# Four transfer buffers in place of two for layer 0's modulation columns beside attention

**Profile.** How to read it: one execution, slowest core, us unless ns; L and a number is a source line. 1 busy time by engine, 2 the same in 40 slices (tenths; PEclk the granted TensorE clock), 3 DMA queues, 4 the chain that set the end, 5 groups by cost and what they waited for, 6 DMA issues and landing times.

```text
span 3228.9 us, 39940 instructions
## 1 busy us (share of the span) xinstructions
PE 3098.0 (96%) x14974; PEld 2494.8 (77%) x14974; DVE 1626.8 (50%) x2738; ACT 1235.4 (38%) x2437; POOL 1367.8 (42%) x1167
## 2 busy tenths in 40 slices
PE   6998899999999999999999999999999999999998
PEld 5676778887766788887878788888887777788886
DVE  7787556623686553224344646554244345565521
ACT  3445332233345432232353534443325434343432
POOL 2340255544431254444432544444454234444443
PEclk9999799999999999999999999999999999999999
DMA  5422346622421132222321122222232111222222
GB/s 215 126 79 98 118 167 243 239 97 75 128 72 33 40 101 97 92 95 88 114 86 40 46 78 80 94 96 96 97 112 95 58 42 53 89 80 97 98 91 73
DMA packets 92976, 316.54 MB, mean 98 GB/s; under 512 B 12016, under 2 KB 12656, under 8 KB 92656
## 3 DMA queue, kind: packets, MB, share of 16 engines
q1 hardware_dynamic: 92784, 313.99, 29.1%
HBM read 301.36 MB, written 2.10 MB: 94 GB/s over the span
## 4 chain that ended last, share of the span: by engine, by line
PE 92%; DVE 4%; issue 2%; DMA 1%; ACT 1%; POOL 0%; SPq 0%; DVEq 0%; ACTq 0%; POOLq 0%
PE bank L199 24%; PE bank L201 24%; PE bank L200 24%; PE bank L1842 3%; PE bank L1800 2%; PE bank L1821 2%; PE bank L494 1%; PE bank L919 1%; PE bank L937 1%; PE bank L939 1%; PE bank L938 1%; PE bank L1081 1%; DMA mod_raw<-in_wmod 1%; PE bank L1905 1%; PE bank L1906 1%
## 5 line engine op out<-in xcount | busy, mean ns | idle before, releaser
L182 POOL TENSOR_TENSOR wl<-raw,wh 128x512 fp32r<-128x512 f32 (+1 forms) x952 | 1246.2, 1313 | 1692.8 <-ACT wh L171 1690.6
L171 ACT ACTIVATE wh<-raw 128x512 fp32r<-128x512 f32 (+1 forms) x952 | 587.3, 623 | 1437.3 <-PE bank L201 1340.5
L199 PE MATMUL bank<-hh,wh 128*128 128x512 f32 x2496 | 1005.7, 403 | 36.9 <-DVE hl L553 24.2
L201 PE MATMUL bank<-hh,wl 128*128 128x512 f32 x2496 | 983.5, 394 | 0.0
L200 PE MATMUL bank<-hl,wh 128*128 128x512 f32 x2496 | 983.3, 394 | 0.0
L199 PEld LDWEIGHTS bank<-hh,wh 128*128 128x128 f32 x2496 | 476.0, 191 | 164.0 <-DVE hl L553 30.6
L201 PEld LDWEIGHTS bank<-hh,wl 128*128 128x128 f32 x2496 | 475.3, 190 | 102.8
L200 PEld LDWEIGHTS bank<-hl,wh 128*128 128x128 f32 x2496 | 476.4, 191 | 95.7 <-issue 0.5
L201 PE MATMUL bank<-hidh,wl 128*128 128x512 f32 x704 | 280.8, 399 | 0.0
L200 PE MATMUL bank<-hidl,wh 128*128 128x512 f32 x704 | 277.4, 394 | 0.0
L199 PE MATMUL bank<-hidh,wh 128*128 128x512 f32 x704 | 276.0, 392 | 0.0
(11 more groups left out here) (389 smaller groups left out, 3959.9 us busy)
## 6 DMA issues: line engine op xcount, KB each, us to landing
raw<-in_w SPq DMA_DIRECT2D x444, 512.0 KB, 3.4
mod_raw2a<-in_wmod SPq DMA_DIRECT2D x28, 512.0 KB, 4.5
mod_raw2b<-in_wmod SPq DMA_DIRECT2D x28, 512.0 KB, 5.0
mod_raw<-in_wmod SPq DMA_DIRECT2D x24, 512.0 KB, 3.6
raw<-in_w SPq DMA_DIRECT2D x32, 384.0 KB, 3.0
first_mods<-in_wmod SPq DMA_DIRECT2D x16, 512.0 KB, 13.8
tmp<-rawb SPq DMA_DIRECT2D x72, 64.0 KB, 2.4
turn<-sine SPq DMA_DIRECT2D x56, 64.0 KB, 2.0
```

Of the source, the lines that this page charges most:

```text
L171: act.activation(self.m.wh[:, t % 2, w_], self.m.raw[:, t % RING, w_], ACT.Copy)\
L182: pool.tensor_tensor(self.m.wl[:, t % 2, w_], self.m.raw[:, t % RING, w_], self.m.wh[:, t % 2, w_].bitcast(F32), ALU.subtract)\
L199: pe.matmul(out, wh, xh, start=start, stop=False)
L201: return pe.matmul(out, wl, xh, start=False, stop=stop)
```

**Old kernel.**

| | us |
|---|---|
| device time, median of 3 runs (lowest to highest) | 3232.46 (3230.28 to 3236.09) |
| the profiled execution: its own time | 3230.66 |
| the profiled execution: span of the trace | 3228.9 |
| TensorE busy | 3098.0 (96%) |
| VectorE busy | 1626.8 (50%) |
| ScalarE busy | 1235.4 (38%) |
| GpSimd busy | 1367.8 (42%) |

**Computes.**

```python
def first_block(x, c, ...):
    c_act = jax.nn.silu(c)
    for l in range(DEPTH):                      # DEPTH = 2, D_MODEL = 1024, SEQ = 512
        mod = c_act @ w_mod[l] + b_mod[l]
        sh_m, sc_m, g_m, sh_f, sc_f, g_f = jnp.split(mod, 6, axis=-1)
        h = rms_norm(x, mix_norm_pre[l]) * (1.0 + sc_m[:, None, :]) + sh_m[:, None, :]
        y = hybrid_mixer(h, positions, ...)     # top-k attention and mLSTM, then @ w_out
        x = x + g_m[:, None, :] * rms_norm(y, mix_norm_post[l])
        h = rms_norm(x, ffn_norm_pre[l]) * (1.0 + sc_f[:, None, :]) + sh_f[:, None, :]
        y = swiglu(h, w_gate_up[l], w_down[l])
        x = x + g_f[:, None, :] * rms_norm(y, ffn_norm_post[l])
    return x
```

**Modification.** The slices go through four buffers: the two in the place of `vm`, and two in the upper half of the region of `y`, whose bytes from 8 KB on held `wt` and `arg` of the mLSTM part, last used before `mout` is complete. Slice n waits for the use of slice n - 4, and each buffer has its own semaphore. The order of the instructions on every engine, the sizes, and the places of `modulate` are the same.

```diff
-    mod_raw = [Arena(nc, vm_at + 4 * D * i, 4 * D)(f"mod_raw1{i}", [P, D]) for i in range(2)]
+    mod_raw = [Arena(nc, at, 4 * D)(f"mod_raw1{i}", [P, D])
+               for i, at in enumerate((vm_at, vm_at + 4 * D, y_at + 8 * D, y_at + 12 * D))]
...
-        mod_in, swapped_in = (mod_in0, mod_in1), (swapped_in0, swapped_in1, swapped_in2)
+        mod_in, swapped_in = (mod_in0, mod_in1, mod_in2, mod_in3), (swapped_in0, swapped_in1, swapped_in2)
...
             for n in range(MODS):
                 if n == 0:
                     sp.wait_ge(mout, MH)
-                if n >= 2:
-                    sp.wait_ge(mod_used, n - 1)
-                sp.dma_start(mod_raw[n % 2][:], a["wmod"][48 * rest_of + MOD_FIRST + n]).then_inc(mod_in[n % 2], 16)
+                if n >= 4:
+                    sp.wait_ge(mod_used, n - 3)
+                sp.dma_start(mod_raw[n % 4][:], a["wmod"][48 * rest_of + MOD_FIRST + n]).then_inc(mod_in[n % 4], 16)
...
             def modulate(n):
                 if n == 0:
                     dve.wait_ge(c_act, 1)
-                dve.wait_ge(mod_in[n % 2], 16 * (n // 2 + 1))
-                raw_, at = mod_raw[n % 2][:], 48 * rest_of + MOD_FIRST + n
+                dve.wait_ge(mod_in[n % 4], 16 * (n // 4 + 1))
+                raw_, at = mod_raw[n % 4][:], 48 * rest_of + MOD_FIRST + n
                 dve.tensor_tensor_reduce(raw_, raw_, cc[:], 1.0, 0.0, ALU.mult, ALU.add,
                                          m.mod[:, at:at + 1]).then_inc(mod_used, 1)
```

More of the change, by code:

```diff
@@ L799, in build @@
         "conv_base", "conv_done", "ones_set", "order", "act_order",
-        "c_in", "c_act", "mod_in0", "mod_in1", "mod_used",
+        "c_in", "c_act", "mod_in0", "mod_in1", "mod_in2", "mod_in3", "mod_used",
         "gate_log", "gate_sums", "m_exp", "wi_turned", "wi_ready", "rows_turned", "cols_ready",
@@ L814, in first_mixer @@
          conv_base, conv_done, ones_set, order, act_order,
-         c_in, c_act, mod_in0, mod_in1, mod_used,
+         c_in, c_act, mod_in0, mod_in1, mod_in2, mod_in3, mod_used,
          gate_log, gate_sums, m_exp, wi_turned, wi_ready, rows_turned, cols_ready,
```

**Forecast.** The prediction took VectorE to bound the last part of layer 0's attention, TensorE the time outside attention. Minus 11.7 us of transfer waits, 2 us put back, makes 9.5 to 10 us less: 3223 us, range 3219 to 3229.

**After the run.** Run time stayed within half a per cent, down by 0.28%.

| | before, us | changed, us |
|---|---|---|
| median (lowest to highest), 19 runs each | 3233.65 (3226.81 to 3241.71) | 3224.51 (3214.95 to 3230.97) |
| profiled execution: its own time | 3230.66 | 3228.50 |
| profiled execution: span | 3228.9 | 3226.8 |

The ratio is 0.9972, 95% interval 0.9965 to 0.9979: 9.1 us less, within 6.8 to 11.3. Where the rest went is part of what follows.

A forecast was written before the change was run, and what follows sets the result against it.

The forecast's parts named there:

- That VectorE's waits for slices lie on the path that sets the end: Layer 0's attention, after 310 us: nine reductions wait for slices on the path setting the end; removing the waits saves 11.7 us.
- That the DMA engines have room: Last 17 us of layer 0's attention: DMA engines are busy only 0.65 of the time, so transfers can start two reductions earlier.
- That 2 us of the 11.7 would come back as other waits: Layer 0's attention: VectorE, no longer held by transfers, meets TensorE and ScalarE, so 2 us of the saving is put back.
- The rival, the clock: 34 us stretch from 366 us: half clock adds 17 us against 9.5 saved, giving 3240 us; chance of slower 0.03.
- The sum, 9.5 to 10 us: Whole kernel: waits on transfers gone less what comes back gives 9.5 to 10 us less; nothing else moves.

**Why the prediction was right, and which term was off.**

**That VectorE's waits for slices lie on the path that sets the end: right.** With two buffers, a slice can be asked for only when the reduction two before it is done, and it lands 3.6 us after that in the median, up to 4.9 us. From 310 us on VectorE often comes to a slice sooner than this, so nine reductions waited, 11.7 us in all. With four buffers 0.7 us of that is left. The main cause of the gain of 9.1 us (ratio 0.9972, interval 0.9965 to 0.9979) is that transfers start earlier and have landed when VectorE comes to them. It was shown by taking that part alone away: with all four places kept but only two transfers under way, the waits on transfers were 14.1 us, layer 0's attention took 88.4 us where the changed kernel took 80.4, and the ratio was 0.9999 (0.9989 to 1.0009).

Not every wait paid. Up to the start of the 17th of the 24 reductions the changed kernel had lost 3.6 us of waits and was still 0.8 us behind the old one (64.9 against 64.1 us after attention's first maximum). From there to the scaling of attention's output, where the last six waits had been 8.0 us, it took 15.5 us in place of 21.9. All of the gain inside attention lies in this last part; what ate the earlier waits is the third step below.

The page of the Trainium skill "DMA: Bandwidth & Descriptors", section "Anatomy of one DMA — SWDGE (gpsimd) path", puts a transfer at about 2.0 us fixed plus its bytes at 436 GB/s, for transfers issued by GpSimd; an estimate from it for 512 KB is 3.2 us. These transfers are issued by SyncE, and the trace of the old kernel has 3.6 us in the median, so it agrees roughly; the trace's figure is the one used here.

**That the DMA engines have room: right.** They were busy 0.65 of the time in the last 17 us of the old attention. In the changed kernel they moved 272 GB/s from 336 to 346 us, busy 0.77, and only one slice came late, by 0.7 us. The transfers did slow one another somewhat: from issue to landing they took 3.9 us in the median and 6.8 us at most, against 3.6 and 4.9 with two buffers. With three transfers under way 2.0 us of waits stayed, and the ratio was 0.9967 (0.9956 to 0.9978), not to be told from four.

**That 2 us of the 11.7 would come back as other waits: mis-sized.** The kinds of waits were the right ones, the products of values and the copy and square on ScalarE. They gave back 4.1 and 1.6 us, 5.7 in all, so layer 0's attention went from 86.0 to 80.4 us in the first pair of traces. The products of values are TensorE's products of the softmax weights with the values; what was missing is TensorE's clock. The old kernel was granted 0.95 from 305 to 323 us and TensorE was busy 11.9 of 18 us; the changed one was granted 0.50 (1.2 GHz) and busy 17.9 of 18 us, and a second trace of it, and one with three transfers under way, were the same. There TensorE at half clock bounds the stretch in VectorE's place.

This was tested with small transposes added on TensorE, which nothing reads, the transfers as they were. The part compared runs from the start of the 9th reduction to that of the 20th, in which none of these kernels waited for a slice. It took 29.4 us in the changed kernel, at a grant of 0.50. With 32 transposes more it took 25.3 us, at 0.84, and with 64 more 24.4 us, at 0.88: 4.1 and 4.9 us less, though TensorE had more to do. In the old kernel the same part took 28.5 us, of which 4.8 us were waits for slices, so without them 23.7. So the half clock took back some 4 to 6 us there, an estimate from these differences; the transposes raised the grant in one trace each, and the clock couldn't be set directly. In the whole of attention, 80.4 us in the changed kernel, 64 more transposes left 77.0 us and 32 more left 80.0 us: the latter trace was 2.0 us behind before its first added transpose, at a lower grant, and waited 2.1 us for its last slice.

The page "TensorE: Matmul & The Clock Gate" of the Trainium skill, section "What's actually happening", says that the default state is throttled and that activity releases the throttle. More work for TensorE did go with a full grant here; but in the changed kernel the records have TensorE busy 17.9 of 18 us while it stayed at 0.50, so here the busy column of the profile did not foretell the grant.

**The rival, the clock: right in kind, far too large in size, and in another place.** The prediction feared half clock over the dense 34 us behind attention and 17 us lost (that is for 34 us spent at half clock; the whole work of that stretch, done at half clock, would lose 34). Behind attention, from 366 to 400 us, the grant was 0.95, and this is no loss: a stretch at half clock that lay at 404 to 416 us before lies at 398 to 410 us now, as attention ended 6.3 us earlier, and from 366 to 396 us the grant was 1.00. Inside attention the half clock cost some 4 to 6 us by the estimate above, and the sign of the result stood.

**The sum, 9.5 to 10 us: met by the timed runs, 9.1 us within 6.8 to 11.3, but in part by luck.** With the 5.7 us that came back in place of 2, and 11.0 us of waits gone in place of 11.7, the prediction's own sum gives 5.3 us. The lengths of layer 0's attention in traces are 86.0 us (before) and 88.4 us (two transfers under way) against 80.4, 79.8 and 81.0 us (changed, twice, and three under way), 5.0 to 8.6 us apart and 6.8 us by the means. Why the medians are some 2 us farther apart than that is open; 6.8 us lies at the edge of the interval. One pair of traces says little on the sum: the spans differ by 2.1 us, because layer 1's attention, which the change doesn't touch, took 62.3 us in one execution and 71.0 in the other, with the clock at 0.84 and 0.50 from 1050 to 1075 us. The same changed kernel, traced again, took 62.3 us there.

**What stays open.** Why the full-clock stretch of the old kernel goes missing in the changed one wasn't found; a high grant was seen there again with the transfers left out after the fourth slice, and with transposes added, in one trace each. Without those transfers attention took 75.1 us, 5.3 us below the changed kernel, at a grant of 0.95 from 304 to 321 us. The kernel with 64 more transposes matches 3.4 us of this with all its transfers; the rest may be its own 1.8 us of waits on transfers and its extra work. From the 9th to the 20th reduction the kernel without those transfers took 23.0 us at a grant of 0.73, less than the 24.4 us at 0.88 with 64 more transposes, so the mean grant alone doesn't set the length. Whether the transfers cost anything besides wasn't measured apart. In the whole time neither kernel can be told from the changed one, so what the half clock costs rests on the traces alone.

**What to carry to other kernels.**

Where an in-order engine works through streamed slices between its other duties, count how long a slice has from being asked for to being needed, where the uses stand closest and not at the mean: here a third buffer took the waits from 14.1 to 2.0 us, and a fourth couldn't be told from it. Before the waits are booked as gain, ask what the freed engine meets next and at which clock: here about half of the waits that went in the traces came back as waits for TensorE and ScalarE. And compare one stage between two traces, not the spans: an untouched stage differed by 8.7 us from one execution to another, nearly as much as the change is worth.

**What the runs showed of the hardware that was not expected.**

TensorE stayed at half clock while its records had it busy 17.9 of 18 us (305 to 323 us), and was at full clock with 14.3 of 17 us busy (304 to 321 us) when it had 64 small transposes more in the stretch around it. Adding matmuls that nothing reads made attention shorter in that trace (77.0 us for 80.4).

Layer 1's attention, with the same instructions in every kernel, took 62.3 to 72.0 us in eight traces, and its length went with the grant from 1050 to 1075 us: 62.3, 62.3 and 64.7 us at 0.84 to 0.86 (the kernel before, the changed one's second trace, 32 more transposes), 66.0 us at 0.66 (only four slices transferred), and 71.0, 69.6, 72.0 and 72.0 us at 0.50 to 0.54 (the changed one's first trace, two and three transfers under way, 64 more transposes). A difference of this size between one trace and another can't be put down to a change elsewhere.
